# Encoder block on eight cores: score groups issued two in a row in the prompt's attention, with one accumulator bank, three background banks and four probability buffers

### Which function is being tuned?

```python
def _block_attention(q, k, v):           # 8 query heads, 2 key/value heads, head size 64
    s = jnp.einsum("bqkgd,bskd->bkgqs", q_blk, k) * HEAD_DIM ** -0.5
    p = jax.nn.softmax(s, axis=-1).astype(v.dtype)
    return jnp.einsum("bkgqs,bskd->bqkgd", p, v)

def _mixer_layer(x, ln_w, w_in, q_norm, k_norm, w_f, b_f, w_out):
    h = _rmsnorm(x, ln_w)
    q, k, v, g_a, u_f, g_f = jnp.split(h @ w_in, SPLITS, axis=-1)
    q = _apply_rope(_rmsnorm(q, q_norm), cos, sin)
    k = _apply_rope(_rmsnorm(k, k_norm), cos, sin)
    y_attn = _block_attention(q, k, v) * jax.nn.silu(g_a)
    y_four = _fourier_mix(u_f, w_f, b_f) * jax.nn.silu(g_f)   # fft2 over tokens and channels, then 128x128 blocks
    return x + jnp.concatenate([y_attn, y_four], -1) @ w_out
# then a final rmsnorm; outputs y_prompt, y_sample
```

### What does the change do?

- The plan has single entries for the scores of a group (S), its exponential (E), the values of a unit (V), the end of a head pair (F, G), where before one entry A held all of a group. In the prompt's chunks the groups go by twos: the scores of two groups in a row, then the values of the two groups before them, with the background placed behind each unit. In the sample's chunks the scores of one group still precede the values of one group; the background of two groups is put behind the second.
- One bank holds the value sums instead of two; background matmuls have three banks instead of two.
- At the end of a head pair VectorE takes a reciprocal and one multiplication by the gate, which frees the bank, and later one multiplication by the reciprocal, where four combined multiplications stood before. If the bank's next user stands in the present pair of groups, the background of the rest of this pair is put ahead of it.
- The probabilities have four buffers instead of three; the Fourier inputs y1b and mtb have one buffer instead of two.
- Ten groups instead of nine run ahead of the regular part.

```diff
@@ -108,7 +108,8 @@
 SIZES = (2, 2)
 S_BASE = (0, SIZES[0])
 ACC = sum(SIZES)
-BG = list(range(ACC + 2, 8))
+N_ACC = 1
+BG = list(range(ACC + N_ACC, 8))
 UNITS = [(C, hp, kt) for C in range(NCH) for hp in range(4) for kt in range(nkt(C))]
 GROUPS = []
 _k = 0
@@ -256,8 +257,8 @@
-EARLY = {32: [0, 1, 2, 3], 33: [4, 5, 6, 7, 8]}
-N_EARLY = 9
+EARLY = {32: [0, 1, 2, 3], 33: [4, 5, 6, 7, 8, 9]}
+N_EARLY = 10
@@ -317,11 +318,11 @@
 AFTER = {
-    "tg": lambda x: [(x[1:], 4)],
-    "eg": lambda x: [(("tg",) + x[1:], 2)],
-    "qn": lambda x: [(("qq", x[1]), 3)],
-    "kn": lambda x: [(("kq", x[1]), 3)],
-    "of": lambda x: [(("os", x[1]), 2)],
+    "tg": lambda x: [(x[1:], 9)],
+    "eg": lambda x: [(("tg",) + x[1:], 5)],
+    "qn": lambda x: [(("qq", x[1]), 7)],
+    "kn": lambda x: [(("kq", x[1]), 7)],
+    "of": lambda x: [(("os", x[1]), 5)],
 }
@@ -333,6 +334,64 @@
     22: parts("ga", 0) + [("wc", 17)], 23: [("tg", "ga", 0), ("qn", 1)], 24: [("eg", "ga", 0), ("qt", 0), ("wc", 18)],
     25: parts("ga", 1), 26: [("tg", "ga", 1), ("wc", 19)], 27: [("eg", "ga", 1)], 28: [("qt", 1)],
 }
+
+
+class Attention:
+
+    def __init__(self, plan):
+        self.plan, self.s, self.e, self.late = plan, 0, 0, []
+
+    def upto(self, s, e):
+
+        while self.s <= min(s, NG - 1) or self.e <= min(e, NG - 1):
+            if self.s <= min(s, NG - 1):
+                self.plan.append(("S", self.s))
+                self.s += 1
+            else:
+                self.plan.append(("E", self.e))
+                self.e += 1
+
+    def unit(self, u):
+
+        C, hp, kt = u
+        self.plan.append(("V", UNIT_NO[u]))
+        if self.late:
+            self.plan.append(self.late.pop())
+        if kt == nkt(C) - 1:
+            self.plan.append(("F", C, hp))
+            self.late = [("G", C, hp)]
+
+    def single(self, i):
+
+        self.upto(i + 2, i + 1)
+        for u in GROUPS[i]:
+            self.unit(u)
+
+    def cycle(self, i, burst, at):
+
+
+        pair_ = [g for g in (i, i + 1) if g < NG]
+        held = []
+        starts = [u for g in pair_ for u in GROUPS[g] if u[2] == 0]
+        for g in pair_:
+            if not burst:
+                self.upto(g + 2, g + 1)
+            elif g == i:
+                self.upto(i + 3, i + 1)
+                self.upto(i + 3, i + 2)
+            else:
+                self.upto(i + 3, i + 3)
+            for u in GROUPS[g]:
+                if N_ACC == 1 and starts and u == starts[-1]:
+                    rest = [n for gg in pair_ for v in GROUPS[gg] for n in [UNIT_NO[v]] if n >= UNIT_NO[u]]
+                    self.plan += held + [x for n in rest for x in at.pop(n, [])]
+                    held = []
+                self.unit(u)
+                held += at.pop(UNIT_NO[u], [])
+                if burst or g > i or g == NG - 1:
+                    self.plan += held
+                    held = []
+        assert not held
 def make_plan():
@@ -344,8 +403,14 @@
         plan += it
         plan += BESIDE_PROMPT.get(T, [])
     side_first, side_its, side_last = pass1(NP, NT)
-    plan += last[:2] + side_first[:8] + [("A", i) for i in EARLY[NP]] + last[2:3] + side_first[8:]
-    plan += [("A", i) for i in EARLY[NP + 1]] + last[3:]
+    att = Attention(plan)
+    plan += last[:2] + side_first[:8]
+    for i in EARLY[NP]:
+        att.single(i)
+    plan += last[2:3] + side_first[8:]
+    for i in EARLY[NP + 1]:
+        att.single(i)
+    plan += last[3:]
     side = [x for it in side_its for x in it] + side_last
     total = float(sum(cost(x) for x in side))
     sides = [[] for _ in range(NC_P)]
@@ -357,29 +422,26 @@
             within = not last_part(x)
         sides[w].append(x)
         c += cost(x)
-    bg = []
+    at = {}
     for C in range(NCH):
         m = inside_long(beside_long(merge(window(C), sides[C])) if C < NC_P else window(C))
-        lo, hi = GROUP_OF[C, 0, 0], GROUP_OF[C, 3, nkt(C) - 1]
+        lo, hi = UNIT_NO[C, 0, 0], UNIT_NO[C, 3, nkt(C) - 1]
         tot = float(sum(cost(x) for x in m))
         if C == 0:
-            lo = max(0, N_EARLY - 3)
-        c, span = 0.0, hi - lo - 6
-        at, done = {}, {}
+            lo = UNIT_NO[GROUPS[N_EARLY][0]] - 6
+        c, span = 0.0, hi - lo - 12
+        done = {}
         for x in m:
-            now = lo + 3 + int(c / tot * span)
+            now = lo + 6 + int(c / tot * span)
             if x[0] in AFTER:
                 now = max([now] + [done[k] + n for k, n in AFTER[x[0]](x) if k in done])
             done[x[:-1] if x[0] in PARTS else x] = now
             at.setdefault(now, []).append(x)
             c += cost(x)
-        bg.append(at)
-    for i in range(NG):
-        if i >= N_EARLY:
-            plan.append(("A", i))
-        for at in bg:
-            plan += at.get(i, [])
-    plan += tail(NCH - 1)
+    for i in range(N_EARLY, NG, 2):
+        att.cycle(i, GROUPS[i][0][0] < NC_P, at)
+    assert not at
+    plan += att.late + tail(NCH - 1)
     return plan
...
@@ -446,7 +509,7 @@
 BANK, BEFORE, LAST_USE = {}, {}, {}
 _banks, _ended, _open = list(range(8)), {b: b - 8 for b in range(8)}, {}
 for _i, _x in enumerate(PLAN):
-    if _x[0] == "A" and len(_banks) == 8:
+    if _x[0] == "S" and len(_banks) == 8:
         PRE_USE = dict(LAST_USE)
         _banks = BG
     _key = None
...
@@ -608,12 +671,13 @@
     sgf = get((4, 256), BF16)
     gb = [get((512,), F32) for _ in range(2)]
     th = [get((512,), F32) for _ in range(2)]
-    pT = [get((512 * max(SIZES),), BF16) for _ in range(3)]
+    pT = [get((512 * SIZES[n % 2],), BF16) for n in range(NPT)]
+    acs = get((4, 64), F32)
     yb2 = get((2, 512), BF16)
     yTa = get((4, 256), BF16)
     yTf = [get((4, 256), BF16) for _ in range(2)]
-    mtb = [get((2, 512), BF16) for _ in range(2)]
-    y1b = [get((2, 512), BF16) for _ in range(2)]
+    mtb = get((2, 512), BF16)
+    y1b = get((2, 512), BF16)
     xT = [get((512,), BF16) for _ in range(4)]
     rcp = get((4,), F32)
     ost = [get((16,), F32) for _ in range(2)]
@@ -625,11 +689,11 @@
         return psum[:, 512 * i:512 * (i + n)]
     def acc(H, t, ab):
-        return bank(ACC + H % 2)[:, (t * 2 + ab) * 65:(t * 2 + ab + 1) * 65]
+        return bank(ACC + H % N_ACC)[:, (t * 2 + ab) * 65:(t * 2 + ab + 1) * 65]
     def piece(i, u, ab, sz):
-        return S_BASE[i % 2] + (ab * sz + u) // 2, (u % 2) * 256
+        return S_BASE[i % 2] + (ab * sz + u) // 2, (ab * sz + u) % 2 * 256
     def job(T):
         return 0 if T < NP else 1
@@ -674,42 +738,42 @@
                                    qT[C % 2][64 * ab:64 * ab + 64, hp, :], start=True, stop=True)
             ins.then_inc(S["qk"], 1)
-        def values(i):
-
+        def values(n):
+
+            C, hp, kt = UNITS[n]
+            H = 4 * C + hp
+            i = GROUP_OF[C, hp, kt]
             g = GROUPS[i]
-            e.wait_ge(S["ex"], i + 1)
-            for n, (C, hp, kt) in enumerate(g):
-                jb = 0 if C < NC_P else 1
-                H = 4 * C + hp
-                if H == 0:
-                    e.wait_ge(S["vx"], kt + 1)
-                if kt == 0:
-                    if H >= 2:
-                        e.wait_ge(S["y"], H - 1)
-                    if hp == 0:
-                        if C:
-                            e.wait_ge(S["vx"], NP if jb == 0 else NT)
-                        e.wait_ge(S["vones"], jb + 1)
-                    if H < 2 and PRE_USE.get(ACC + H) is not None:
-                        e.wait_ge(S[freed(PRE_USE[ACC + H])[0]], freed(PRE_USE[ACC + H])[1])
-                for t in range(2):
-                    for ab in range(2):
-                        b, o = piece(i, n, ab, len(g))
-                        o += (b - S_BASE[i % 2]) * 512 + t * 128
-                        ins = e.matmul(acc(H, t, ab), pT[i % 3][:, o:o + 128], vx[jb][:, kt, ab, :],
-                                       start=(kt == 0 and t == 0 and ab == 0), stop=(kt == nkt(C) - 1), skip_group_check=True)
-                ins.then_inc(S["pv"], 1)
+            u = g.index((C, hp, kt))
+            jb = 0 if C < NC_P else 1
+            if u == 0:
+                e.wait_ge(S["ex"], i + 1)
+            if C == 0 and hp == 0:
+                e.wait_ge(S["vx"], kt + 1)
+            if kt == 0:
+                if H >= N_ACC:
+                    e.wait_ge(S["ac"], H + 1 - N_ACC)
+                elif PRE_USE.get(ACC + H) is not None:
+                    e.wait_ge(S[freed(PRE_USE[ACC + H])[0]], freed(PRE_USE[ACC + H])[1])
+                if hp == 0:
+                    if C:
+                        e.wait_ge(S["vx"], NP if jb == 0 else NT)
+                    e.wait_ge(S["vones"], jb + 1)
+            for t in range(2):
+                for ab in range(2):
+                    b, o = piece(i, u, ab, len(g))
+                    o += (b - S_BASE[i % 2]) * 512 + t * 128
+                    ins = e.matmul(acc(H, t, ab), pT[i % NPT][:, o:o + 128], vx[jb][:, kt, ab, :],
```

(77 more changed lines are left out.)

### What does the profiler show before the change?

One profiled execution on the slowest core, in us unless ns is written; L12 is line 12 of the kernel. 1 busy time (PEld: TensorE's weight loads), 2 busy tenths in 40 slices (PEclk: granted clock), 3 DMA queues, 4 the chain that ended last, 5 costly groups with the idle time before them and its releaser, 6 DMA issues.

```text
span 2404.6 us, 83106 instructions; the slowest of 8 cores (2397.0 to 2404.6 us)
## 1 busy us (share of the span) xinstructions
PE 2223.6 (92%) x30224; PEld 1193.0 (50%) x30224; DVE 1156.7 (48%) x2866; ACT 2108.5 (88%) x2337; POOL 648.7 (27%) x1065
## 2 busy tenths in 40 slices
PE   5988799999999999999999999999999999999997
PEld 3544445555455554555555545555455555555543
DVE  3774576666766667666776643232323232323213
ACT  3647688888888888888888999999999999999996
POOL 3880343233432344223442322020202020202000
PEclk9988899999999999999999999999999999999998
DMA  8943222322212222222212210101010101010100
GB/s 266 318 143 126 93 84 64 102 85 76 68 58 88 84 76 68 67 85 86 77 59 75 77 49 21 37 21 37 21 37 20 38 20 38 20 38 20 37 2 37
DMA packets 81573, 169.44 MB, mean 70 GB/s; under 512 B 15776, under 2 KB 36000, under 8 KB 81184
## 3 DMA queue, kind: packets, MB, share of 16 engines
q1 hardware_dynamic: 81184, 164.12, 21.3%
HBM read 120.04 MB, written 44.04 MB: 68 GB/s over the span
## 4 chain that ended last, share of the span: by engine, by line
PE 56%; ACT 25%; issue 7%; DVE 4%; POOL 3%; DMA 2%; SPq 1%; ACTq 0%; DVEq 0%; POOLq 0%
ACT arena L862 24%; PE psum L699 18%; PE psum L673 18%; PE psum L847 4%; PE psum L799 3%; PE psum L810 3%; PE psum L744 2%; PE psum L785 2%; DMA ysp<-arena 1%; ACT arena L897 1%; PE psum L752 1%; PE psum L820 1%; PE psum L719 1%; PE psum L829 1%; DVE arena L1093 1%
## 5 line engine op out<-in xcount | busy, mean ns | idle before, releaser
L862 ACT ACTIVATE arena<-psum 128x1024 bf16<-128x1024 f32 x2048 | 1985.7, 1056 | 180.6 <-PE psum L673 129.8
L673 PE MATMUL psum<-arena 64*128 64x256 bf16 x8192 | 814.5, 275 | 93.4 <-ACT arena L862 84.8
L699 PE MATMUL psum<-arena 128*128 128x65 bf16 x16384 | 879.5, 196 | 1.7 <-ACT arena L862 0.7
L699 PEld LDWEIGHTS psum<-arena 128*128 128x128 bf16 x16384 | 628.6, 98 | 441.9 <-issue 441.5
L673 PEld LDWEIGHTS psum<-arena 64*128 64x128 bf16 x8192 | 256.7, 94 | 579.3 <-issue 556.6
L847 PE MATMUL psum<-arena 128*128 128x512 bf16 x768 | 246.7, 381 | 6.5 <-DVE arena L1093 5.4
L1180 POOL TENSOR_SCALAR arena<-arena 128x1 f32<-128x1 f32 x96 | 20.7, 216 | 545.6 <-DVE arena L965 509.2
L1073 DVE COPY arena<-psum 128x512 f32<-128x512 f32 x96 | 66.1, 688 | 153.9 <-PE psum L810 105.6
L1202 POOL TENSOR_SCALAR arena<-arena 128x8 f32<-128x8 f32 x48 | 9.6, 200 | 470.7 <-DVE arena L1048 468.5
L799 PE MATMUL psum<-arena 128*128 128x512 bf16 x384 | 125.9, 381 | 6.1 <-DVE arena L1093 6.1
L785 PE MATMUL psum<-arena 128*128 128x512 bf16 x384 | 123.3, 380 | 5.6 <-DMA arena<-hts 5.6
(11 more groups left out here) (88 smaller groups left out, 2359.3 us busy)
## 6 DMA issues: line engine op xcount, KB each, us to landing
arena<-xs SPq DMA_DIRECT2D x80, 512.0 KB, 3.5
arena<-xp SPq DMA_DIRECT2D x64, 512.0 KB, 4.6
yp<-arena SPq DMA_DIRECT2D x32, 512.0 KB, 2.9
hts<-arena SPq DMA_DIRECT2D x48, 256.0 KB, 4.6
arena<-hts SPq DMA_DIRECT2D x24, 512.0 KB, 3.6
arena<-w_in SPq DMA_DIRECT2D x32, 256.0 KB, 7.1
yo<-arena SPq DMA_DIRECT2D x16, 512.0 KB, 2.7
arena<-mt SPq DMA_DIRECT2D x24, 256.0 KB, 4.1
```

The source lines that it names most:

```text
L673: ins = e.matmul(bank(b)[:, o:o + 256], kT[jb][64 * ab:64 * ab + 64, kt * 128:(kt + 1) * 128], qT[C % 2][64 * ab:64 * ab + 64, hp, :], sta ...
L699: ins = e.matmul(acc(H, t, ab), pT[i % 3][:, o:o + 128], vx[jb][:, kt, ab, :], start=(kt == 0 and t == 0 and ab == 0), stop=(kt == nkt(C) ...
L862: e.activation(pT[i % 3][:, 0:512 * len(g)], bank(S_BASE[i % 2], len(g)), AF.Exp, scale=0.125).then_inc(S["ex"], 1)
```

### How long did it take before?

| | before |
|---|---|
| device time, median of 3 runs | 2407.26 us (2406.93 to 2490.74) |
| the profiled execution | 2406.1 us, span of its slowest core 2404.6 us |
| PE busy | 2223.6 us (92%) |
| ACT busy | 2108.5 us (88%) |
| DVE busy | 1156.7 us (48%) |
| POOL busy | 648.7 us (27%) |
| chain that ended last | PE 56%, ACT 25%, issue 7%, DVE 4% |

### What was expected?

The prediction took TensorE to bound the prompt and ScalarE the sample. From 2407 us it took 102 us for fewer changes of form and added 10 us for waits: about 2315 us, 8 in 10 between 2280 and 2370.

### Faster or slower?

The kernel now needs 0.89% more time.

The change made the kernel slower by 0.9%: 2428.69 us (median) against 2407.16 us for the kernel before on the same chip, ratio 1.0089 with a 95% interval of 1.0077 to 1.0101. 2315 us had been predicted.

A forecast was written before the change was run, and what follows sets the result against it.

The forecast's parts named there:

- TensorE sets the prompt's pace: Prompt's attention: an exponential every 1.18 us against 0.95 us in the sample, so ScalarE could go about 0.23 us per group faster.
- Each change between 64-row scores and 128-row matmuls costs 0.1 us: Prompt, TensorE: two changes per two groups instead of four save 0.1 us per group, about 102 us over 1015 groups.
- The waits that this brings cost 10 us: Prompt: the second group's scores wait for an exponential with all values behind them; 10 us more than the 18.2 before.
- The third background bank gives back a few us: Background matmuls: the third bank was to give a few us back; the sum has no separate term for it.
- In the sample the time stays: Sample's attention: ScalarE stays the limit, one exponential every 0.95 us, and the time does not change.
- The single accumulator costs little: Head pairs' ends: two short VectorE operations free the one bank, with background or scores in between; little expected from it.
- The strongest way to a slower end: Values wait for VectorE at 96 head pairs, perhaps 1 us each, and score ties eat the prompt's gain: near 2460 us.

### Why was the prediction wrong?

It forecast 2315 us, faster by 92 us; measured were 2428.7 us, slower by 21.5 us. The prompt gained nothing because the second scores of a pair wait for exponentials, about 7.5 us in each chunk, more than the 6 us that the new order saves; the kernel got slower because the sample's background, held back by twos, made its chunks 3 us longer.

**TensorE sets the prompt's pace: right, but not with as much room as was read.** In the kernel before, exponentials came every 1.18 us in the prompt, and ScalarE does one in 0.95 us in the sample. With every exponential cut to half the prompt's chunks (64 groups, 32 pairs) shrank only from 75.9 to 74.9 us.

**Each change between 64-row scores and 128-row matmuls costs 0.1 us: right.** From the first of four scores to the first matmul behind them took 0.329 us, so 0.658 us for two groups; an unbroken block of eight took 0.543 us: 0.115 us saved on that side alone. With the exponentials cut to half, so that they bind nothing, the new order took 71.2 us per chunk against 74.9, and without its own waits on queries and accumulator it would have been about 6 us, or 0.1 us per group, ahead. TensorE's busy time fell by 49 us in the changed kernel. The Trainium skill (TensorEngine Tiling (Array Packing), Key Properties) says that changing the tiling mode drains TensorE; the trace agrees so far as a change costs time, the 0.115 us above.

**The waits that this brings cost 10 us: this step failed, and it is the main cause that the prompt gained nothing.** The forecast compared rates, 1.18 us against 0.95 us per group. What binds is a round trip. There are two sets of score banks. A pair's second scores need the bank set whose exponential is the last of the pair before, and so they start no sooner than 2.64 us after that pair's first score: 0.55 us until the first exponential starts, 1.95 us for two, 0.14 us until the scores go. TensorE's own work for a pair with little background takes 2.0 us. So the second scores wait, with values and background of two groups behind them in TensorE's program; the wait makes this pair long (about 2.6 us), the next finds its banks free and is short (2.0 us), and so on in turn. In the changed kernel 57% of the blocks of eight were split, and the mean block took 0.777 us where 0.543 would do and 0.658 stood before: 0.23 us per pair, 32 pairs per chunk, 7.5 us per chunk, about 120 us in the prompt, where 10 us had been allowed. (The blocks that ran at the lower clock, told below, are in this mean.) The run with half exponentials shows that the wait is the cause: it took 4.7 us off a chunk in the new order, and 1.0 us in the old. One group at a time, such a wait has only one group's values and background behind it. Putting the prompt back to one group at a time (its background behind each group and not behind each unit), with the rest of the change in place and the sample's background mended, took 2400.0 us against 2407.1: as built, the two-group order is a small loss.

**A second wait was not seen at all.** Scores of a new chunk need its transposed queries, and in the two-group order they come sooner after the last query transpose. They waited 14.9 us in 800 us for VectorE's copy of it, 2.5 us before. Moving that transpose ahead of one projection removed the wait and took the kernel from 2407.1 to about 2392 us (both with the sample's background behind each group; two executions of the second, on another chip). In that form the two-group order is about 8 us ahead of one group at a time, 2392 against 2400.0 us: of the 92 us forecast, that much is there.

**The third background bank gives back a few us: not shown for the bank alone.** With two accumulators and two background banks in the changed kernel, and no background moved ahead of a new head pair's values, the prompt grew by 2.6 us per chunk and the sample began 38 us later; waits for a background bank are about half of it. Without these three the prompt would have come out slower and not even. With the prompt one group at a time, all the rest of the change together moved the sample's start only from 1413.7 to 1408.0 us, which is the few us forecast.

**In the sample the time stays: wrong, and the main cause that the whole is slower.** Its chunks went from 120.5 to 123.5 us, and the sample as a whole from 962 to 984 us between its first and last exponential, about 22 us, which is the whole measured loss. The cause is one line of the new plan: the background of two groups is held back and put behind the second. ScalarE takes a group every 0.94 us there, 0.90 at best, and TensorE is busy 93% of the time, so there is little slack. Held by twos, the background makes the steps between the scores of neighbouring groups 0.88 and 1.05 us in turn, and the short ones don't make up for the long ones; where the accumulator was waited for as well, 1.70 us passed and ScalarE idled 0.67 us. With the background behind each group again, and nothing else changed, the steps were 0.94 and 0.95 us, the chunks 120.6 us and the kernel 2407.1 us. The forecast had read the sample as bound by ScalarE and safe for that reason; it had named the held background in the description of the change and not priced it.

**The single accumulator costs little: right.** It stayed in the run just told, where no wait for it shows in the sample and its chunks are within 0.1 us of before. With the held background it was waited for, 6.4 us from 1450 to 2350 us; two accumulators, with the two other changes just named for that run, brought the sample's chunks from 123.5 to 122.6 us.

**The strongest way to a slower end** had been the single accumulator, 1 us for each of 96 head pairs, while the scores' tie to the exponentials eats the gain. The second half of this came true, and the first did not: the slower end came by another way, in the sample's order of background.

Open: how the other parts of the change (banks, fourth probability buffer, the multiplications at the end of a head pair, single Fourier buffers, tenth early group) share in the 7 us by which the run with all of them but neither the two-group order nor the held background beats the kernel before; and how the small loss of the two-group order as built divides between the waits, the place of the background and the clock told below.

### What carries over to other kernels?

When two engines hand work back and forth through two buffers, don't compare their rates: add up the round trip (start of the producer's block, latency to the consumer, the consumer's time for all that it holds, latency back) and compare that with the producer's own time for a block. Batching on the producer seems to need buffers for the batch plus those that the consumer is still reading (no run here had a third set of score banks, so this is not shown); with two sets and batches of two the saving of 0.1 us per group on TensorE was real and, as built, was all waited away. And where one engine is saturated, the other's order still counts: the same filler work in doses twice as large cost 2.5% of a stage in which the filler's engine was 93% busy.

### What did the runs show of the hardware that was not expected?

TensorE's clock fell to its lower level in the middle of the kernel, behind short waits. In the changed kernel (core 5) at a chunk's border, PE waited for the copied queries,

```profile
424.75 0.54 PE L766 MATMUL psum<-arena 128*128 128x65 bf16 x12
427.10 1.03 PE L737 MATMUL psum<-arena 64*128 64x256 bf16 x8 [1.81 <-DVE arena L1135]
```

and the clock granted just after (stretch, busy time of PE, PEld, DVE, ACT, POOL, granted clock, DMA share, GB/s) was

```profile
424.00:427.20 3.20, 1.34 (x28) 1.05 (x28) 2.85 (x5) 1.94 (x2) 0.74 (x2) 0.99 0.39 150
427.20:430.60 3.40, 3.12 (x35) 1.71 (x34) 0.92 (x3) 2.71 (x3) 0.00 (x0) 0.50 0.39 157
```

0.50 is 1.2 GHz; eight scores that otherwise show 0.61 us show 1.03 us. The Trainium skill (TensorE: Matmul & The Clock Gate, Part 1: The HAM clock gate) says that recent activity decides between these two levels, and the trace agrees. Between 300 and 1400 us this core spent 31 us at the lower level in the kernel after and 10 us in the kernel before, so such waits cost somewhat more than their own length. The median of the eight cores was 34 us after and 14 before; 43 us with the sample's background mended (the prompt's plan is the same in these two, so the 9 us between them are spread between executions), 27 with the transpose moved as well, and 9 with the prompt one group at a time. At half the clock at most half of such time is lost, so an estimate from these figures is that the lower clock took up to 10 us of the forecast gain in the kernel after, against 120 us of waits. But between the two-group order and one group at a time it is up to 17 us, more than the 7 us by which their times differ: whether the clock is what makes the two-group order the slower one was not tested.
